# A 1-core block kernel: weights laid out chunk by chunk, attention stages by column chunk and by tile

### Which function is being tuned?

```python
mod = silu(c) @ ada_w[i] + ada_b[i]              # six rows: shift, scale, gate, twice; modc the same from c_ctx
h = modulate(rms_norm(x, norm1_gain[i]), sh1, sc1)
q, k, v = project_qkv(h, w_qkv[i], q_norm_gain[i], k_norm_gain[i], rope)   # per head: rms_norm, rotation
o = attention of q over [kc, k], [vc, v]         # 8 heads of 128, 2 key/value heads; last layer: window and sink
x = x + g1 * (o @ w_o[i])
h2 = modulate(rms_norm(x, norm2_gain[i]), sh2, sc2)
x = x + g2 * peer_ffn(h2, peer_w_q[i], peer_sub_keys[i], peer_u[i], peer_v[i])
# peer_ffn: per row and head, top 16 of 128 x 128 experts, each with a row of u and one of v gathered
# context rows xc: the same with modc, in the first layer only
```

### Which lines change?

The host lays each weight matrix out chunk by chunk, so that a load is one run for each partition: 16 KB for a chunk of 2 MB, 8 KB for one of `peer_w_q`. In the attention stages the chunk of keys and values is projected first and the query chunks after it; VectorE norms and rotates chunk by chunk, with the 22 steps of the beside experts spread between as 6, 6, 4 and 6, and TensorE transposes in the same order. In the latents and last stages the transposes of `o`, the output projection, the product with the gate, the second norm and its transposes of the first tile are put among the heads of the second tile, and the modulation rows of the second norm are loaded after the first norm. In the context stage this tail stays behind the heads.

```diff
...
-    qkv = [(c, g) for c in range(3) for g in (0, 2) if g in (q_tiles if c < 2 else h_tiles)]
+    qkv = [(c, g) for c in (2, 0, 1) for g in (0, 2) if g in (q_tiles if c < 2 else h_tiles)]
     order += [("qkv", c, g) for c, g in qkv]
     order += [("mA", 1), ("mA", 2)] if context else []
-    order += [("QT", hp) for hp in range(5)]
+    turned_pairs = (4, 0, 1, 2, 3)
+    order += [("QT", hp) for hp in turned_pairs]
+    g0, g1 = q_tiles
+    tail = lambda g: [("oT", g), ("wo", g, 0), ("wo", g, 1), ("h2T", g)]
+    among = {} if context else dict(zip((9, 10, 12, 16), tail(g0)))
...
-    chunk = lambda w, c: w.rearrange("(k p) n -> p k n", p=P)[:, :, c * 512:(c + 1) * 512]
...
-    rows_of = lambda w, m, i: w.rearrange("(k p) n -> p k n", p=P)[:, 2 * i:2 * i + 2, 2048 * m:2048 * (m + 1)]
-    plan = [(rows_of(ada, 0, i), ("mL", 0, i)) for i in range(4)] if context else []
-    plan += [(chunk(wqkv, c), ("qkv",) + [x for x in qkv if x[0] == c][-1]) for c in range(3)]
-    plan += [(rows_of(ada, m, i), ("mL", m, i)) for m in (1, 2) for i in range(4)] if context else []
-    plan += [(chunk(wo, c), ("wo", c)) for c in range(2)]
+    plan = [(ada[0, i], ("mL", 0, i)) for i in range(4)] if context else []
+    plan += [(wqkv[c], ("qkv",) + [x for x in qkv if x[0] == c][-1]) for c in (2, 0, 1)]
+    plan += [(ada[m, i], ("mL", m, i)) for m in (1, 2) for i in range(4)] if context else []
+    plan += [(wo[c], ("wo", g1, c)) for c in range(2)]
...
-            e.dma_start(rows_in(g) if g[0] == "mL" else ring[where], src).then_inc(loaded[where], 16)
+            e.dma_start(flat_ring[where], src).then_inc(loaded[where], 16)
...
+        if not context:
+            e.wait_ge(h_ready, nh)
+            for j in (1, 0):
+                e.dma_start(mod[:, j, :], rows[0:1, 3 + j, :].to_broadcast([P, D])).then_inc(mods_in[2], 16)
...
+            if not context and i == 9:
+                transposed(("oT", g0))
+            if not context and i == 13:
+                square_of(0)
...
-        e.wait_ge(x_ready, 2)
-        if not context:
-            for j in (1, 0, 2):
-                e.dma_start(mod[:, j, :], rows[0:1, 3 + j, :].to_broadcast([P, D])).then_inc(mods_in[1], 16)
...
+            transposed(("h2T", g0))
+            transposed(("oT", g1))
+            square_of(1)
+            e.dma_start(mod[:, 2, :], rows[0:1, 5, :].to_broadcast([P, D])).then_inc(mods_in[1], 16)
+            transposed(("h2T", g1))
...
-        more(22)
...
+        def squared(c):
+            h0, n, tiles, gain, r = parts[c]
+            for x in qkv:
+                if x[0] == c:
+                    e.wait_ge(*st.emptied(("qkv",) + x))
+            spot = flat(QT[:, h0:h0 + n, :], "p h n -> p (h n)")[:, 0:len(tiles) * n * HD2]
...
+            up = HD2 if gain == 0 else 1
+            e.tensor_scalar(r, r, up / HD2, EPS * up, ALU.mult, ALU.add).then_inc(var, 1)
             mark()
...
+        def finished(c, turn):
+            h0, n, tiles, gain, r = parts[c]
+            y = by_head(y_all(h0, n, tiles))
             e.wait_ge(rstd, turn)
-            if h0 == 0:
-                e.tensor_scalar(r, r, HD2 ** -0.5, None, ALU.mult).then_inc(*own.up())
-                e.wait_ge(*own.now)
-            y_of = lambda g: Y[:, g - n0, h0 * HD2:(h0 + n) * HD2].rearrange("p (h d) -> p h d", d=HD2)
-            for j, g in enumerate(tiles):
-                e.tensor_tensor(y_of(g), y_of(g), wide(r[:, j * n:(j + 1) * n], [P, n, HD2], 2), ALU.mult).then_inc(*own.up())
-            e.wait_ge(*own.now)
-            for g in tiles:
-                done = e.tensor_tensor(y_of(g), y_of(g), qkg[:, gain:gain + 1, :].to_broadcast([P, n, HD2]), ALU.mult)
-                if part != "latents" and h0 and g == tiles[-1]:
-                    done.then_inc(y_ready, 1)
-                else:
-                    done.then_inc(*own.up())
-        if not context:
+            e.tensor_tensor(y, y, wide(r.rearrange("p (g h) -> p g h", h=n), [P, len(tiles), n, HD2], 3), ALU.mult).then_inc(*own.up())
+            e.wait_ge(*own.now)
+            e.wait_ge(late, 48 if context else 64)
+            done = e.tensor_tensor(y, y, wide(qkg[:, gain, :], [P, len(tiles), n, HD2], 1, 1), ALU.mult)
...
+                yr = Y[:, g - n0, h0 * HD2:(h0 + n) * HD2].rearrange("p (h a b d) -> p h a b d", h=n, a=2, b=2)
+                y1, y2 = yr[:, :, :, 0, :], yr[:, :, :, 1, :]
+                tab = lambda name: wide(L(name)[:, g * 64:(g + 1) * 64].rearrange("p (a d) -> p a d", a=2), [P, n, 2, 32], 1)
+                ta = [work[:, 1024 * g + 256 * j:1024 * g + 256 * j + 64 * n].rearrange("p (h a d) -> p h a d", h=n, a=2) for j in range(4)]
+                e.tensor_tensor(ta[0], y1, tab("cos2"), ALU.mult).then_inc(*own.up())
...
+        squared(2)
+        more(6)
+        squared(0)
+        finished(2, 2)
+        more(4)
+        finished(0, 3)
+        squared(1)
+        more(6)
+        finished(1, 4)
...
+        def projected(g, c):
+            to = prod[x_step.n % 2]
+            e.wait_ge(*st.computed(("wo", g, c)))
+            if x_step.n >= 2:
+                e.wait_ge(x_ready, x_step.n - 1)
+            e.tensor_tensor(to, st.pair(("wo", g, c))[:, 0, :], mod[:, 2, c * 512:(c + 1) * 512], ALU.mult).then_inc(*st.empties(("wo", g, c)))
+            e.wait_ge(*st.emptied(("wo", g, c)))
+            xv = xs[g][:, c * 512:(c + 1) * 512]
+            e.tensor_tensor(xv, xv, to, ALU.add).then_inc(*x_step.up())
+
+        def variance(j):
+            e.wait_ge(sumsq, nh + j + 1)
+            rms_rows(e, rs2[:, j:j + 1], ss2[:, j:j + 1], D).then_inc(var, 1)
+            mark()
+
+        def second_norm(j):
+            g = q_tiles[j]
+            e.wait_ge(rstd, 5 + j)
+            e.scalar_tensor_tensor(out=rows2(g), in0=xs[g], scalar=rs2[:, j:j + 1], in1=mod[:, mod_row(v, 1), :], op0=ALU.mult, op1=ALU.mult).then_inc(*own.up())
+            e.wait_ge(*own.now)
+            e.tensor_tensor(rows2(g), rows2(g), mod[:, mod_row(v, 0), :], ALU.add).then_inc(h_ready, 1)
+
+        if not context:
+            e.wait_ge(mods_in[2], 32)
+            scaled(1, 16, [0])
...
+            if i in (11, 13):
+                projected(g0, (i - 11) // 2)
+            if i == 14:
+                variance(0)
+            if i == 15:
+                second_norm(0)
...
+            for c in range(2):
+                more(3)
+                projected(g1, c)
+            variance(1)
+            second_norm(1)
+            e.wait_ge(mods_in[1], 32)
...
+        def tail_group(group):
+            g = group[1]
+            n = q_tiles.index(g)
+            if group[0] == "oT":
+                e.wait_ge(*st.emptied(("o", 8 * n + 7)))
+                transposes(group)
+            elif group[0] == "wo":
+                e.wait_ge(*st.emptied(("oT", g)))
+                e.wait_ge(*landed(("wo", g1, group[2])))
+                project(group, weights_of(("wo", g1, group[2])), (g,))
+            else:
+                e.wait_ge(h_ready, nh + n + 1)
+                transposes(group, rows2)
...
+            e.wait_ge(y_ready, 1 if hp == 4 else 2 + hp // 2)
...
+            if i in among:
+                tail_group(among[i])
...
-            e.dma_start(wq_half[f % 2], wq[:, :, f * S:(f + 1) * S]).then_inc(wq_in[f % 2], 16)
+            e.dma_start(wq_flat[f % 2], wq[f]).then_inc(wq_in[f % 2], 16)
...
-    plan = [(("qk", 0), by_k(512), w_in[:, :, 0:512], ("qk", 1)), (("qk", 2), by_k(512), w_in[:, :, 512:1024], ("qk", 3)), nat[0],
-            ("o", by_k(512), w_in[:, :, 1536:2048], "o"), ("v", by_k(512), w_in[:, :, 1024:1536], "v"), nat[1], nat[2]]
-    plan += [("cmp", by_j, A["cmp_w1"][l].rearrange("p (c j h) -> p c j h", c=2, j=16), "cmp")]
-    plan += [(("wo", c), by_k(512), w_out[:, :, 512 * c:512 * (c + 1)], ("wo", c)) for c in range(2)]
-    plan += [(("ff1", c), by_k(512), w1[:, :, 512 * c:512 * (c + 1)], ("ff1", c)) for c in range(8)]
-    plan += [(("ff2", c), by_f, w2[:, 4 * c:4 * c + 4, :], ("ff2", c)) for c in range(8)]
+    nat = [(("nat", c), by_k(n), w_nat[c], ("nat", c)) for c, n in enumerate(nat_w)]
+    plan = [(("qk", 0), by_k(512), w_in[0], ("qk", 1)), (("qk", 2), by_k(512), w_in[1], ("qk", 3)), nat[0],
+            ("o", by_k(512), w_in[3], "o"), ("v", by_k(512), w_in[2], "v"), nat[1], nat[2]]
+    plan += [("cmp", by_j, A["cmp_w1"][l], "cmp")]
+    plan += [(("wo", c), by_k(512), w_out[c], ("wo", c)) for c in range(2)]
+    plan += [(("ff1", c), by_k(512), w1[c], ("ff1", c)) for c in range(8)]
+    plan += [(("ff2", c), by_f, w2[c], ("ff2", c)) for c in range(8)]
...
+def in_blocks(w, n):
+
+    w = np.asarray(w)
+    layers, rows, cols = w.shape
+    return np.ascontiguousarray(w.reshape(layers, rows // P, P, cols // n, n).transpose(0, 3, 2, 1, 4).reshape(layers, cols // n, P, rows // P * n))
...
+    w_in = np.asarray(arrays["w_in"])
+    arrays["w_in"], arrays["w_nat"] = in_blocks(w_in[:, :, 0:IF0], 512), in_blocks(w_in[:, :, IF0:], NAT_CHUNK)
```

(170 more changed lines are left out.)

19 lines of the change are left out of this document (6 added, 13 removed).

### What did one profiled run look like?

One profiled execution on the slowest core, in us unless ns is written; L12 is line 12 of the kernel. 1 busy time (PEld: TensorE's weight loads), 2 busy tenths in 40 slices (PEclk: granted clock), 3 DMA queues, 4 the chain that ended last, 5 costly groups with the idle time before them and its releaser, 6 DMA issues. The chain is left out here.

```text
span 3405.3 us, 25126 instructions
## 1 busy us (share of the span) xinstructions
PE 2522.5 (74%) x7884; PEld 1413.4 (42%) x7884; DVE 2155.7 (63%) x5140; ACT 475.2 (14%) x1396; POOL 1329.6 (39%) x1090
## 2 busy tenths in 40 slices
PE   5786196599996479972567888887766768888876
PEld 2353164467454348431444333333333433333432
DVE  1439745866566766557857667777526377777774
ACT  0210011100012100000111111111112111111111
POOL 0000023655463556545734445444300054454542
PEclk8888597599997589986678999999978889999998
DMA  6645164799995779987848999999850199999996
GB/s 253 251 179 220 60 236 164 267 326 385 379 339 189 247 276 393 378 306 272 290 148 361 418 418 419 419 422 421 354 196 25 44 415 419 418 419 422 421 421 283
DMA packets 248921, 1044.63 MB, mean 307 GB/s; under 512 B 20518, under 2 KB 53398, under 8 KB 176852
## 3 DMA queue, kind: packets, MB, share of 16 engines
q0 software_dynamic: 147456, 805.37, 59.7%
q1 hardware_dynamic: 93584, 222.23, 17.6%
q10 hardware_dynamic: 7748, 15.43, 1.3%
HBM read 1040.23 MB, written 2.72 MB: 306 GB/s over the span
## 5 line engine op out<-in xcount | busy, mean ns | idle before, releaser
L1173 POOL DMA_INDIRECT sb_beside_slots<-in_peer_uv,sb_beside_chosen x512 | 599.5, 1171 | 409.8 <-DVE sb_xc L1165 261.9
L1146 DVE SCALAR_TENSOR_TENSOR sb_beside_slots<-sb_beside_slots,sb_beside_H 128x1024 f32<-128x1024 f32 x256 | 312.8, 1223 | 261.6 <-DMA sb_beside_slots<-in_peer_uv,sb_beside_chosen 260.0
L1165 DVE SCALAR_TENSOR_TENSOR sb_xc<-sb_beside_slots,sb_beside_small,sb_xc 128x1024 f32<-128x1024 f32 x254 | 325.5, 1282 | 3.9 <-DMA sb_beside_slots<-in_peer_uv,sb_beside_chosen 2.0
L174 PE MATMUL psum<-sb_f_arena,sb_f_ring 128*128 128x256 f32 (+1 forms) x1344 | 297.5, 385 | 8.6 <-issue 8.6
L174 PEld LDWEIGHTS psum<-sb_f_arena,sb_f_ring 128*128 128x128 f32 (+1 forms) x1344 | 252.7, 188 | 53.0 <-issue 10.6
L174 PE MATMUL psum<-sb_f_ring,sb_f_arena 128*128 128x512 f32 (+2 forms) x448 | 195.8, 599 | 5.5 <-DVE sb_f_arena L1769 5.5
L1079 PE MATMUL psum<-sb_latents_ring,sb_latents_scores 128*128 128x512 f32 x304 | 147.4, 636 | 50.1 <-ACT sb_latents_scores L1037 50.1
L1079 PE MATMUL psum<-sb_last_ring,sb_last_scores 128*128 128x512 f32 x276 | 138.9, 653 | 51.2 <-ACT sb_last_scores L1037 51.2
L2036 PE MATMUL psum<-sb_f_ring,sb_f_arena 128*128 128x512 f32 x384 | 165.4, 592 | 0.0
L1079 PE MATMUL psum<-sb_beside_slots,sb_latents_scores 128*128 128x512 f32 x288 | 139.5, 630 | 32.3 <-ACT sb_latents_scores L1037 32.3
L935 POOL DMA_INDIRECT sb_latents_ring<-in_peer_uv,sb_latents_scores x76 | 92.2, 1213 | 132.4 <-PE psum L1079 90.8
(11 more groups left out here) (503 smaller groups left out, 4778.0 us busy)
## 6 DMA issues: line engine op xcount, KB each, us to landing
sb_f_ring<-in_w_ff SPq DMA_DIRECT2D x32, 2048.0 KB, 12.4
sb_context_ring<-in_ada_w SPq DMA_DIRECT2D x24, 2048.0 KB, 9.7
sb_f_ring<-in_w_in SPq DMA_DIRECT2D x8, 2048.0 KB, 14.0
sb_f_ring<-in_w_in SPq DMA_DIRECT2D x6, 1904.0 KB, 12.3
sb_context_ring<-in_peer_w_q SPq DMA_DIRECT2D x8, 1024.0 KB, 8.0
sb_beside_slots<-in_peer_uv,sb_beside_chosen POOLq DMA_INDIRECT x512, 6.4
sb_f_ring<-in_w_out SPq DMA_DIRECT2D x4, 2048.0 KB, 8.0
sb_latents_ring<-in_peer_w_q SPq DMA_DIRECT2D x8, 1024.0 KB, 25.1
```

The source lines that it names most:

```text
L174: last = e.matmul(out, a, b, start=(i == 0), stop=(i == len(terms) - 1))
L1146: e.scalar_tensor_tensor(out=self.u_slot[s % 4], in0=self.u_slot[s % 4], scalar=1.0, in1=self.H[:, s // (PH * TOPK), :], op0=ALU.mult, op1 ...
L1165: e.scalar_tensor_tensor(out=acc, in0=row, scalar=wn, in1=acc, op0=ALU.mult, op1=ALU.add).then_inc(self.added, 1)
L1173: return e.indirect_dma_start(out=to, out_offset=None, in_=self.table, in_offset=bass.IndirectOffsetOnAxis(ap=at, axis=0), element_offset= ...
```

### What were the times without the change?

| | |
|---|---|
| time, median of 3 runs | 3406.18 us (3397.04 to 3407.48) |
| profiled execution, its own time | 3407.1 us |
| profiled execution, span | 3405.3 us |
| mean granted TensorE clock | 0.861 of full speed |
| busy: TensorE matmul, VectorE, GpSimd, ScalarE | 2522.5, 2155.7, 1329.6, 475.2 us |
| DMA moved | 1044.63 MB, mean 307 GB/s |
| DMA packets | 248921, of them 176852 under 8 KB |

### What did the forecast say?

It took VectorE's work around the last stage's projections and VectorE in the latents head loop as limits. Last stage 29, latents 33 and weights, context and first blocks 13 made 75 less of 3406: 3332 us, 8 in 10 between 3285 and 3375.

### Faster or slower?

Change in run time: -0.30%.

| | before | after |
|---|---|---|
| median of 20 runs each | 3406.13 us | 3395.27 us |
| ratio | | 0.9970 (95%: 0.9962 to 0.9979) |
| span of the profiled execution | 3405.3 us | 3397.8 us |
| mean granted TensorE clock | 0.861 | 0.859 |

The account below looks back on a forecast made before the run.

Parts of the forecast that it names:

- Weights: Weight loads, context stage and first blocks: longer runs leave the gathers more of the DMA engines, 13 us less together.
- Latents stage: Latents attention: 10 us less at the front, 9 at the end, 14 of output projection hidden in head loop; 33 us.
- The 33 us booked: Latents attention: whole gain forecast there, while some 55 us of beside steps on VectorE stay in front.
- 23 were booked: Latents attention behind the first score: 9 us less at the end and 14 us of output projection hidden.
- Last stage: Last attention: 34 us before first score falls to about 14, 20 less; 19 behind output projection to 10, 9 less.
- the loop: Last attention's head loop: the 27.7 us output projection is only moved, since TensorE is nearly full there; no gain.
- The rival: First blocks: 16 KB runs hold up beside gathers, VectorE stalls beyond the attention savings, 3430 us; slower had chance 0.05.

### Why was the prediction wrong?

The forecast was 75 us less: 62 from the new staging of the last stage and the latents stage, and 13 from the new layout, the context stage and the first blocks. Measured were 11. The main cause is that the staging gave far less than booked and the length of the weight runs took most of that: with the new staging and the old layout the kernel took 3378.42 us, 25 less than before, and with both 3395.27, so the long runs cost about 17 us where the layout was meant to give some. With the new layout and the old staging it took 3430.78 against 3403.45 before, and with the weights in their new place but the runs cut to the old length 3377.95.

- "Weights: longer runs leave the gathers more of the DMA engines, 13 us less, the context stage and the first blocks together." This step failed, in sign. The loads themselves did land sooner, the median of the latents' query, key and value weights in 19.1 us instead of 30.5, but TensorE had waited only 7.0 us for the first of them (2.9 after). What shares the engines with them got less: in 22 us of the latents stage, at 402 and 419 GB/s, the gathers moved 5.45 MB beside weight packets of 2.0 KB and 2.96 MB beside packets of 14.2 KB; with the new staging in both, 4.98 MB beside short runs. A gather issued there landed after 16.3 us (median) instead of 7.9. This is the rule that the Trainium skill gives in "DMA: Bandwidth & Descriptors", section "Queues, rings and completion order": each DMA engine goes in turns through the queues that have work for it, a whole packet of one before it switches. The trace agrees in direction: the longer the packet of one queue, the smaller the share of the other. In packets the two queues moved 1490 (gathers) and 1684 (weights) before, close to turn by turn, and 806 and 366 after; why the gathers got more than every second turn there stays open. The context stage did gain 7.7 us, but 6.3 of them also came with the old layout, and the first blocks gained nothing (1072.5 us before, 1076.5 after).
- At the start of the first block the long runs cost another 10.6 us, which the forecast had at nothing: the small parameter loads share the engines with the first 6 MB of weights, and TensorE waited 66.7 us for them instead of 56.0. Holding the weights back until the small loads had landed gave 3381.73 us, 13 to 14 less than the change. The start of the kernel shows the same on a smaller scale: the first matmul, which waits for the load of the sub-keys (`sb_context_sub`), came at 23.2 us instead of 20.4, and at 21.1 with the new staging and the old layout.
- "Latents stage: 10 us less at the front, 9 at the end, half of the output projection, 14 us, hides in the head loop: 33." Measured with both parts 2.5 more, with the new staging alone 6.9 less. That VectorE sets this stage was said, and the runs bear it out: without the beside steps (and so without their gathers) it took 149.2 us instead of 285.9. The failed step is the size of the gain on a stage whose engine is nearly full. VectorE's 209 us of work do not change, and with its waits for gathers (41.6 us) they took 250 of 283 us before. The 33 us booked are all that was left, as if VectorE would never wait for anything else. With the new staging alone work and gather waits take 254 of 276.5 us (209.0 and 44.6), so about 10 us of the other waits went and the gathers took 3 of them back; with the long runs the gather waits are 59.6 us, and 268 of 286 are taken. The front did not shrink by 10 us: from the first norm's transposes to the first score it took 119.7 us before, 125.2 with the new staging alone and 130.4 with both. The gain came behind the first score, 12.4 us with the new staging alone and 8.3 with both, where 23 were booked. Splitting the 22 steps between the chunks was not at fault: in one piece, with the long runs, 3396.12 us.
- "Last stage: 20 us less before the first score, 9 less behind the output projection." Measured 17.6 and 1.5, 19.1 of 29. The front is right in mechanism and nearly in size (16.5 us stayed between the last projection and the first score, where 14 were forecast). Behind the second tile's projection 9.2 us remain, as forecast (10), but the head loop, forecast to grow by no more than the projection moved into it, grew from 47.4 to 69.9 us, by 22.5 where half of the 27.7 us is 13.9. The mis-sized term is the loop: 4.2 of the 8.6 us beyond the projection are TensorE's waits for the product with the gate, which VectorE does between the heads; the rest, in which the first tile's norm and transposes fall too, was not taken apart.
- The rival, long runs that stall the beside gathers through both first blocks and end it at 3430 us, slower, had a chance of 5%. Its mechanism is what the runs show, but not its place: the first blocks grew by 4.0 us only, although VectorE's gather waits there rose from 218.5 to 239.5 us; the latents attention (9.4 us) and the start of the first block (10.8 us) paid most of it, both against the new staging alone. That the new layout alone ended at 3430.78 us is luck, since the rival's time was meant for the whole change, which became faster.

What stays open: why the layout costs the latents attention 14.2 us with the old order and 9.4 with the new, where VectorE's gather waits grew by 11.2 and 15.0; why its front took 5.5 us longer with the new staging alone; and whether the 4 us more in the first blocks are the gathers again, as the profiles of the kernels with old runs scatter there by as much (1072.5 to 1077.0 us).

### What carries over to other kernels?

In this kernel longer runs made their own loads land sooner (2 MB of `w_ff` in 9.7 us instead of 12.4, median) and the transfers beside them later (gathers at the start of the latents stage in 16.3 us instead of 7.9). So look first who waits: if no engine waits for the long transfer, and one waits for short ones or gathers beside it, try short runs, or send the short loads out first; here either gave 13 us or more. And before a gain is booked in a stage, add up the busy time and the waits of its fullest in-order engine. Work moved off any other engine's path gains at most what that sum leaves, as long as the waits stay as they are: here 33 us, of which about 10 came.

### What did the runs show of the hardware?

Runs of 2 KB were little slower in bulk than runs of 16 KB: beside the gathers the engines moved 402 GB/s before and 404 with the new staging alone, 419 with the change and 400 with the new layout alone. The weight queue's share of the engines' time fell only from 17.6% to 16.9% over the whole span, with a fifth of the packets. The small loads of the first block, at most 96 KB each and 0.31 MB in all, were issued on another queue at the same time as 6 MB of weights. With 16 KB runs TensorE went on 20.6 us after the last of them was issued (408.15 to 428.78 us), after the last weight load, issued at 405.00 us, had landed (19.1 us); with runs of the old length it went on after 9.9 us (413.17 to 423.05), while the weights still took 21 to 26 us to land; with the weights held back, after 3.4 us.
